# The first slab of weights in three pieces among the tiles of x, and half of the scaling on ScalarE

### Which function is being tuned?

```python
def rmsnorm(x, g):
    xf = x.astype(jnp.float32)
    y = xf * lax.rsqrt(jnp.mean(xf * xf, axis=-1, keepdims=True) + RMS_EPS)
    return (y * g.astype(jnp.float32)).astype(x.dtype)

def token_mixing(x, pos, dsa_fn, mem_k, mem_v, ...):
    p = rmsnorm(x, norm_mix_g) @ w_in
    a_q, a_k, a_v, i_q, i_k, i_w, p_b, c_q, gates = split_last(p, IN_SIZES)
    ...                                  # three branches: sparse attention, a recurrence, cross attention
    merged = (g[:, :, 0] * (o_a @ w_branch_a) + g[:, :, 1] * (o_b @ w_branch_b)
              + g[:, :, 2] * (o_c @ w_branch_c))
    return x + merged @ w_out, ...       # then rmsnorm and an MLP with a squared relu
```

### What was edited?

The first slab is fetched in three transfers, for tiles 0 and 1, 2 and 3, and 4 to 7 of the weights, each in turn behind a pair of x (the first has a semaphore of its own, the second counts on the semaphore of x pair 1, the third on the slab's). TensorE waits for each piece ahead of the first tile that needs it. VectorE scales only the even tiles; ScalarE scales the odd ones with a Copy that has a scale, each pair's ahead of its squares, under a new semaphore `x_odd`. Both engines wait at pair 1 for 32 counts, that is for x and for the piece of weights. Four semaphores of later stages are folded into two: `v_tok` and `o_feat` become `io_turned`, `v_tok_out` and `o_tok` become `io_out`, with the counts shifted to suit.

```diff
-            stream(0, 1)
-            for n in range(1, 4):
-                x_pair(n)
+            kw = 160
+            for n, (first_k, last_k, sem) in enumerate(((0, 2, "head_in"), (2, 4, "x_in1"), (4, KT, "slab0"))):
+                if n:
+                    x_pair(n)
+                sp.dma_start(ring[:, kw * first_k:kw * last_k],
+                             i["slabs"][0, :, kw * first_k:kw * last_k]).then_inc(s[sem], 16)
+            x_pair(3)
             sp.dma_start(cst[:, 0:first], i["const"][:, 0:first]).then_inc(s["ones_in"], 16)
...
-            slab_wait(pe, 0)
             for k in range(KT):
-                pe.wait_ge(s["x_scaled"], k + 1)
+                if k == 0:
+                    pe.wait_ge(s["head_in"], 16)
+                elif k == 2:
+                    pe.wait_ge(s["x_in1"], 32)
+                elif k == 4:
+                    slab_wait(pe, 0)
+                pe.wait_ge(s["x_odd" if k % 2 else "x_scaled"], k // 2 + 1)
                 job(0, xg3, only=k)
...
             def square(n, src, N, k):
+                if n == 0 and k % 2 == 0:
+                    act.wait_ge(s[f"x_in{k // 2}"], 32 if k // 2 == 1 else 16)
+                    if k == 0:
+                        act.wait_ge(s["vec_in"], 32)
+                    act.activation(xg3[:, k + 1], src[:, k + 1], ACT.Copy, scale=v_("norm_mix_g", k + 1)).then_inc(s["x_odd"], 1)
                 if KT * n + k >= 2:
                     act.wait_ge(s["norm_ss"], KT * n + k - 1)
-                if n == 0 and k % 2 == 0:
-                    act.wait_ge(s[f"x_in{k // 2}"], 16)
...
             for k in range(KT):
-                dve.wait_ge(s[f"x_in{k // 2}"], 16)
-                dve.tensor_scalar(xg3[:, k], xT3[:, k], v_("norm_mix_g", k), None, ALU.mult).then_inc(s["x_scaled"], 1)
+                dve.wait_ge(s[f"x_in{k // 2}"], 32 if k // 2 == 1 else 16)
+                if k % 2 == 0:
+                    dve.tensor_scalar(xg3[:, k], xT3[:, k], v_("norm_mix_g", k), None, ALU.mult).then_inc(s["x_scaled"], 1)
                 add_square(0, k)
```

More of the change, by code:

```diff
@@ L914, in job @@
                 if only in (None, 0):
-                    slab_wait(pe, sl)
+                    if n:
+                        slab_wait(pe, sl)
                     bank_free(n, pe)
@@ L1101, in _ @@
                 mm = pe.transpose(ps[0:w, t // 4, P * (t % 4):P * (t % 4 + 1)], av[:, P * t:P * t + w], ident)
-            mm.then_inc(s["v_tok"], 1)
+            mm.then_inc(s["io_turned"], 1)
             pe.wait_ge(s["norm_out"], 16)
@@ L1148, in _ @@
             pe.wait_ge(s["tables"], 9)
-            pe.wait_ge(s["v_tok_out"], 2)
+            pe.wait_ge(s["io_out"], 2)
             pe.wait_ge(s["tables"], 2)
@@ L1209, in _ @@
             for hb in range(2):
-                pe.wait_ge(s["o_tok"], hb + 1)
-                pe.transpose(ps[:, s_bank[hb] + 3, P:2 * P], ot[:, hb], ident).then_inc(s["o_feat"], 1)
+                pe.wait_ge(s["io_out"], hb + 3)
+                pe.transpose(ps[:, s_bank[hb] + 3, P:2 * P], ot[:, hb], ident).then_inc(s["io_turned"], 1)
             pe.wait_ge(s["s_exp"], 2)
@@ L1284, in _ @@
             fill("c", 3)
-            pe.wait_ge(s["o_tok"], 3)
-            pe.transpose(ps[:, 0, P:2 * P], ct, ident).then_inc(s["o_feat"], 1)
+            pe.wait_ge(s["io_out"], 5)
+            pe.transpose(ps[:, 0, P:2 * P], ct, ident).then_inc(s["io_turned"], 1)
             def wide(b, w, src):
@@ L1694, in _ @@
                 evac(n)
-            act.wait_ge(s["v_tok"], 1)
-            act.activation(vt[:, 0:4], cut(ps[:, 0], 0, 4, P), ACT.Copy).then_inc(s["v_tok_out"], 1)
-            act.activation(vt[0:NS, 4], ps[0:NS, 1, 0:P], ACT.Copy).then_inc(s["v_tok_out"], 1)
+            act.wait_ge(s["io_turned"], 1)
+            act.activation(vt[:, 0:4], cut(ps[:, 0], 0, 4, P), ACT.Copy).then_inc(s["io_out"], 1)
+            act.activation(vt[0:NS, 4], ps[0:NS, 1, 0:P], ACT.Copy).then_inc(s["io_out"], 1)
             evacs("pre", 0)
@@ L1746, in _ @@
                 act.wait_ge(s["vs_used"], 4 * (hb + 1))
-                act.activation(ot[:, hb], ps[:, sb_ + 3, 0:P], ACT.Copy).then_inc(s["o_tok"], 1)
+                act.activation(ot[:, hb], ps[:, sb_ + 3, 0:P], ACT.Copy).then_inc(s["io_out"], 1)
             for hb in range(2):
-                act.wait_ge(s["o_feat"], hb + 1)
+                act.wait_ge(s["io_turned"], hb + 2)
                 for g in range(2):
@@ L1812, in _ @@
             act.wait_ge(s["mvs_used"], 1)
-            act.activation(ct, ps[:, 0, 0:P], ACT.Copy).then_inc(s["o_tok"], 1)
+            act.activation(ct, ps[:, 0, 0:P], ACT.Copy).then_inc(s["io_out"], 1)
             evacs("c", 3)
-            act.wait_ge(s["o_feat"], 3)
+            act.wait_ge(s["io_turned"], 4)
             act.activation(cq3[:, :, SEQ:TOK], cut(ps[:, 0], P, 4, NS), ACT.Copy).then_inc(s["oC_out"], 1)
```

### What does the profiler show before the change?

How to read it: one execution, slowest core, us unless ns; L and a number is a source line. 1 busy time by engine, 2 the same in 40 slices (tenths; PEclk the granted TensorE clock), 3 DMA queues, 4 the chain that set the end, 5 groups by cost and what they waited for, 6 DMA issues and landing times.

```text
span 1271.7 us, 25154 instructions
## 1 busy us (share of the span) xinstructions
PE 1208.5 (95%) x10591; PEld 1078.6 (85%) x10594; DVE 706.7 (56%) x1126; ACT 407.8 (32%) x792; POOL 87.8 (7%) x148
## 2 busy tenths in 40 slices
PE   7999999899999999999999999999999999999994
PEld 5658777577777788888798889999999999999994
DVE  6889999432442743753663386655444345344445
ACT  2110355343224333442452342242332132133120
POOL 1100000011130520020010020000000000000000
PEclk9999999999999999999999999999999999999997
DMA  9121644244100220230141145621223212212201
GB/s 339 43 106 66 206 123 150 88 165 152 61 11 26 89 98 19 75 122 19 62 148 61 46 139 175 252 100 67 95 72 102 98 67 100 100 67 100 100 34 71
DMA packets 39506, 127.64 MB, mean 100 GB/s; under 512 B 5234, under 2 KB 17522, under 8 KB 30178
## 3 DMA queue, kind: packets, MB, share of 16 engines
q1 hardware_dynamic: 36674, 120.95, 27.1%
q0 software_dynamic: 1440, 4.56, 1.1%
q10 hardware_dynamic: 1280, 0.53, 0.2%
HBM read 111.88 MB, written 14.13 MB: 99 GB/s over the span
## 4 chain that ended last, share of the span: by engine, by line
PE 82%; DVE 13%; ACT 2%; issue 1%; DMA 1%; DVEq 0%; SPq 0%; ACTq 0%
PE ps L949 13%; PE ps L948 13%; PE ps L952 13%; PE ps L976 6%; PE ps L929 5%; PE ps L985 5%; PE ps L1340 4%; DVE R L2055 4%; PE ps L987 4%; PE ps L986 4%; DVE small L2054 3%; PE ps L1291 2%; DVE small L2120 1%; PE ps L971 1%; DVE R L2271 1%
## 5 line engine op out<-in xcount | busy, mean ns | idle before, releaser
L560 ACT ACTIVATE wh<-land 128x1024 fp32r<-128x1024 f32 (+1 forms) x120 | 116.2, 970 | 184.7 <-PE ps L952 184.7
L570 DVE TENSOR_TENSOR wl<-land,wh 128x1024 fp32r<-128x1024 f32 (+1 forms) x120 | 135.2, 1127 | 26.7 <-ACT wh L560 25.9
L976 PE MATMUL ps<-xn,ring 128*128 128x272 f32 x576 | 148.4, 400 | 0.0
L948 PE MATMUL ps<-xhi,wh 128*128 128x272 f32 x512 | 138.3, 288 | 2.3 <-DVE wl L570 1.2
L949 PE MATMUL ps<-hl,wh 128*128 128x272 f32 x512 | 138.2, 289 | 0.0
L949 PE MATMUL ps<-xlo,wh 128*128 128x272 f32 x512 | 138.1, 289 | 0.0
L948 PE MATMUL ps<-hh,wh 128*128 128x272 f32 x512 | 138.1, 288 | 0.0
L976 PEld LDWEIGHTS ps<-xn,ring 128*128 128x128 f32 x576 | 104.1, 190 | 24.3 <-issue 6.2
L985 PE MATMUL ps<-xhi,wh 128*128 128x272 f32 x384 | 121.3, 316 | 1.3 <-ACT pb L1652 1.3
L987 PE MATMUL ps<-xhi,wl 128*128 128x272 f32 x384 | 110.8, 288 | 0.0
L986 PE MATMUL ps<-xlo,wh 128*128 128x272 f32 x384 | 110.6, 288 | 0.0
(11 more groups left out here) (417 smaller groups left out, 2341.8 us busy)
## 6 DMA issues: line engine op xcount, KB each, us to landing
land<-in_slabs SPq DMA_DIRECT2D x48, 1024.0 KB, 4.8
ring<-in_slabs SPq DMA_DIRECT2D x17, 1024.0 KB, 6.8
gates<-R SPq DMA_DIRECT2D x24, 272.0 KB, 2.4
merge<-gates SPq DMA_DIRECT2D x24, 272.0 KB, 4.2
land<-in_slabs SPq DMA_DIRECT2D x12, 512.0 KB, 3.9
xT<-in_mks SPq DMA_DIRECT2D x8, 512.0 KB, 5.5
R<-in_kv SPq DMA_DIRECT2D x24, 128.0 KB, 2.0
pb<-in_kv SPq DMA_DIRECT2D x24, 128.0 KB, 2.0
```

The source lines that it names most:

```text
L560: act.activation(hi, src, ACT.Copy).then_inc(s["weights_hi"], 1)
L570: eng.tensor_tensor(lo, src, hi.bitcast(F32), ALU.subtract).then_inc(s["weights_lo"], 1)
L948: pe.matmul(ps[:, b + h, 0:HALF], whi[:, k], hi[k][:, c], start=a, stop=False)
L976: mm = pe.matmul(ps[:, b, 0:HALF], W[:, k, c0_:c0_ + w], xn3[:, k, cols], start=a, stop=z)
```

### How long did it take before?

| | |
|---|---|
| median of 3 runs | 1271.76 us (1271.44 to 1275.68) |
| the profiled execution | 1273.48 us, span 1271.7 us |
| TensorE matmul busy | 1208.5 us (95%) |
| VectorE busy | 706.7 us (56%) |
| ScalarE busy | 407.8 us (32%) |
| chain that ended last | PE 82%, DVE 13%, ACT 2%, issue 1%, DMA 1% |
| granted TensorE clock, mean | 0.99 |

### What was expected?

The prediction took TensorE to set the pace where the change acts. From 1271.76 us it subtracted 1.2 us for the earlier first matmul, with almost nothing for ScalarE's scaling, giving about 1270.5 us, range 1268.8 to 1272.6 us.

### What happened to the run time?

Slower: a run takes 0.83% more time than it did.

| | before | changed |
|---|---|---|
| median of 20 runs | 1273.91 us | 1287.76 us |
| lowest and highest | 1271.33, 1288.48 us | 1273.36, 1291.88 us |
| runs above 1280 us | 3 of 20 | 16 of 20 |
| profiled execution, span | 1271.7 us | 1287.0 us |
| mean granted TensorE clock in it | 0.99 | 0.979 |

The kernel became slower: the ratio of the times is 1.0083, with a 95% interval of 1.0059 to 1.0106. The executions of either kernel fall into two groups, one near 1271 to 1276 us and one near 1286 to 1292 us, with nothing between; the change moves most of them from the first group to the second, and both profiles are typical of the larger group of their kernel.

The account below looks back on a forecast made before the run.

Parts of the forecast that it names:

- the bound of the first 18 us: At the start, TensorE sets the pace: after the first slab lands at 7.36 us, its 32 matmuls fill 10.54 us without a gap.
- VectorE's slack: In the first job, VectorE finishes scaling at 15.55 us, TensorE is busy until 18.03 us; moving half to ScalarE saves almost nothing.
- The earlier first matmul: At the start, the first matmul moves from 7.49 to about 6.3 us, 1.2 us earlier; about 0.7 to 1.2 us stays.
- The second pair of x: In the first job, it should land near 8.6 us in place of 9.47 us, before TensorE asks at 9.6 us.
- the later chain is VectorE and TensorE work that shifts with the start: Behind the first job, the later work moves earlier with the start, and the merged semaphores keep the order.
- The strongest way to a longer time: In the first job, pieces leave gaps, TensorE keeps about 0.42 us a matmul and ends at 19.7 us: 1273.5 us in all.
- A chance of 0.03 for slower: For the whole kernel, the chances given were faster 0.03, same 0.94, slower 0.03.

### Why was the prediction wrong?

**Main cause.** The change lets TensorE start sooner, but the 64 pages of index keys that it needs at 70 us come hardly sooner, because SyncE fetches 48 of them one by one, a page in 1.22 us. In the profiled execution TensorE therefore sits idle for 1.61 us ahead of them, and its granted clock then reads 0.50 for about 30 us. The matmuls on the pages take 3.76 us a group in place of 1.96 us, the step behind them starts 13.67 us later than before, 16 of 20 executions lie above 1280 us, and the median goes from 1273.91 to 1287.76 us. With the changed start kept and that gap filled by four matmuls whose result nobody reads, none of 12 executions was above 1280 us and the median was 1273.86 us. With the old start and the pages made to come late, so that TensorE waited 6.6 us for them, all 5 executions took 1295.20 to 1298.06 us.

**What bounds the start.** The prediction took TensorE as the bound of the first 18 us, running slowly at first, with VectorE's scaling off its path. This held: with the slab in pieces and all the scaling left on VectorE, TensorE was ready for the pages at 69.26 us, no later than with the full change (69.73 us). With half of the scaling on ScalarE and the slab whole, no change of the time could be measured (ratio 1.0016, 0.9988 to 1.0044). VectorE's slack was misread, though. It was put at over 2 us, up to the end of the first job, but the matmuls on the last tile begin at 16.95 us, 1.4 us after that tile is scaled; with the pieces and all the scaling on VectorE, only 0.24 us are left there.

**The earlier first matmul.** It was forecast at about 6.3 us, 1.2 us sooner, and came at 6.29 us against 7.49 us. The second pair of x was expected near 8.6 us; the first tile of it was scaled from 8.79 us on. The sum of squares even came 1.56 us sooner: the other 0.36 us are a first job of 10.17 in place of 10.54 us, which was not forecast. The Trainium skill's page "Perfetto Trace Analysis" (DMA Optimizations) states that splitting a transfer into smaller ones may let some work start sooner; the trace agrees, as the first matmul started 1.2 us sooner.

**The step that failed: "the later chain is VectorE and TensorE work that shifts with the start".** The chain of waits of the kernel before runs through VectorE from 66 to 92.7 us, and that chain did shift: VectorE came to its last step there at 89.80 us (the 100.75 us at which it starts, less its wait of 10.95 us) in place of 91.39 us. But a chain names only what came last. Beside it stood SyncE's 48 address loads and issues, which don't shift with the start, and for which the change even puts two more issues in front (the first page is asked for at 10.23 us in place of 9.32 us). In the kernel before, the last page landed 0.17 us after TensorE was ready, so whatever TensorE gained at the start had to turn into idle time there. TensorE was ready 1.57 us sooner (69.73 against 71.30 us) and went on 0.13 us sooner. The wait by itself delayed nothing, as the work behind it began no later than before, and in the kernel before TensorE even had 0.95 us to spare behind the pages, in a wait for VectorE. What it cost was the clock, and for that the prediction has no term: the work on the pages took 29.2 us in place of 15.6 us, and became the longest way to the next step. Whether the executions of the changed kernel without this loss keep a part of the earlier start is not shown: there are four, at 1273.36 to 1275.69 us, none of them profiled, and the scatter of the kernel before (1271.33 to 1275.68 us in its lower group) would hide a gain of 1 us.

**The risk that was mis-sized.** The strongest way to a longer time was put at 1273.5 us, by gaps that leave TensorE at its slow pace within the first job. The kind of harm was right, a gap that costs TensorE its pace, but the place and the size were not: the gap opened more than 50 us later, ahead of 15.6 us of work that then took nearly twice as long. A chance of 0.03 for slower was far too low. The three times known when it was given, 1271.44 to 1275.68 us, did not show the second group, in which 3 of the 20 executions of the same kernel lie that were compared later.

**Can the loss be had back.** With two of SyncE's 48 pages issued by ScalarE, which had no other work then, TensorE found them ready at 69.73 us, no execution of 11 was above 1280 us, and the median was 1273.43 us (ratio to the kernel before 0.9989, 0.9968 to 1.0010). The Trainium skill's page "Perfetto Trace Analysis" (DMA Optimizations) states that where generating descriptors is the bottleneck, seen as an engine busy with its own slices rather than actual DMA time, balancing the transfers over several issuing engines may help; the trace agrees in that SyncE's queue spends its 1.22 us a page on address loads and issues, and that the wait of 1.61 us was gone. Whether the 1.5 us of the earlier start then reach the end is open: in the profiled execution the step behind the pages starts 1.50 us sooner than in the kernel before and the span is 1.4 us shorter (1270.3 against 1271.7 us), but the scatter of the runs hides a gain of this size.

### What carries over to other kernels?

Before counting on an earlier start, look for the next wait on something that does not start earlier, also beside the chain of waits, and read how long that wait is now: where a transfer lands 0.17 us after its reader is ready, an earlier start turns into idle time of the reader. Where the reader is TensorE, a wait that opens can cost much more than its own length, as here, where the work behind it ran at half the clock; so move the transfers up, or give TensorE other work to do, together with the change. When the times of a kernel fall into two groups, a profile of one execution tells little of the change; compare the groups' shares.

### What did the runs show of the hardware?

- **Idle time and the clock.** In the profiled executions, idle time ahead of the pages of 0.49 us, 1.6 us, 1.9 us and 6.6 us was followed by a granted clock of 0.50 (1.2 GHz); 0.17 us was not. The Trainium skill's page "TensorE: Matmul & The Clock Gate" (Part 1) states that a monitor of how busy TensorE has been sets its clock to 1.2 or 2.4 GHz; the traces agree in that the clock went from 1.00 to 0.50 behind idle time. The length of the idle time alone does not settle it: a wait of 1.57 us at 41 us left the clock at 1.00 in the profiles of the kernel before and of the changed one, and was followed by 0.50 in the kernel with half of the scaling on ScalarE and the slab whole. What decides in the single execution stays open.
- **How long it stays low.** In the changed kernel TensorE was busy without a break from 71.34 us on, with matmuls on 64 of the 128 rows, and the clock still read 0.50 up to 103 us. It rose after the first matmuls of 128 rows, which began at 100.57 us. The kernel before with late pages shows the same order: 0.50 while the 64-row matmuls ran, up to 108.32 us, where those of 128 rows began, and still 0.50 in the window from 110 to 111 us. What made it rise was not tried.
- **A slow start that the clock column doesn't show.** TensorE begins at about half its pace, a matmul every 0.45 us in place of 0.23 us, though the granted clock is printed as 1.00. It speeds up at 13.5 us in the kernel before, at 11.7 us in the changed one and at 10.6 us with half of the scaling on ScalarE and the slab whole; so the 32 matmuls of the first job took 10.54, 10.17 and 9.14 us. What sets that time is not known.
- **Four transfers are not one in four parts.** On SyncE, three issues of whole slabs took 1.51 us in the kernel before; the four quarters of one slab held its queue for 5.62 us, the first two for 0.45 us each and the last two for 1.76 and 2.83 us. The reason was not looked for.
